# Token mix from PSUM with one scaled copy in a loop over head pairs, and another order of loads and sums in the front

### Which function is being tuned?

```python
def _front(x, c, w_ada, b_ada, g_norm, w_in):
    mod = jnp.dot(jax.nn.silu(c), w_ada) + b_ada
    shift, scale, gate = jnp.split(mod, 3, axis=-1)
    h = _rms(x) * g_norm * (1 + scale[:, None, :]) + shift[:, None, :]
    cols = jnp.einsum('btd,dn->btn', h, w_in)
    return _split(cols), gate
...
def _wkv_scan(S0, r, decay, k, v, kk, a):
    def step(S, inp):
        r_t, d_t, k_t, v_t, kk_t, a_t = inp
        Sk = jnp.einsum('bhij,bhj->bhi', S, kk_t)
        S = S * d_t[:, :, None, :] - Sk[..., None] * (kk_t * a_t)[:, :, None, :] + v_t[..., None] * k_t[:, :, None, :]
        return S, jnp.einsum('bhij,bhj->bhi', S, r_t)
...
def _rwkv(p, z, shift0, S0, mu_shift, w0, w_decay2, a0, w_a2, k_k, k_a, r_k, gn_g, gn_b):
    prev = jnp.concatenate([shift0[:, None, :].astype(p.dtype), p[:, :-1]], axis=1)
    xs = p + (prev - p) * mu_shift
    ...
    w = -jax.nn.softplus(-(w0 + jnp.tanh(wl) @ w_decay2)) - 0.5
    decay = jnp.exp(-jnp.exp(w.astype(jnp.float32)))
    a = jax.nn.sigmoid(a0 + al @ w_a2)
    kk = (k * k_k.reshape(RW_HEADS, RW_HEAD)).astype(jnp.float32)
    kk = kk * lax.rsqrt(jnp.maximum(jnp.sum(kk * kk, -1, keepdims=True), 1e-24))
    k = k * (1 + (a - 1) * k_a.reshape(RW_HEADS, RW_HEAD))
    S, o = _wkv_scan(S0, r, decay, k, v, kk, a)
    ...
    o = o + jnp.sum(r * k * r_k, -1, keepdims=True) * v
    o = o.reshape(B, T, RW_WIDTH) * jax.nn.silu(z)
    return o, S, p[:, -1]
```

### What does the change do?

Pair loop:

- ScalarE makes one scaled copy (mu times the product, shifted by one token) instead of a shifted copy and a scaled one. VectorE reads the unshifted product in PSUM and multiplies it by 1 - mu, in two halves of 260 tokens; the banks are given back after VectorE's read.
- The square of the key is made before the scaled key, and each has its own semaphore.
- Two one-column activations are added: a Ln after the gates, and a Sigmoid ahead of the last gram of a turn.
- VectorE makes the bonus between the two decayed grams W0 and W1, instead of after both.

Front:

- The first panel is asked for when the third quarter of x has landed, the vectors after it; the mask is asked for between panels 1 and 2, on another queue.
- The sums of squares of each pair of tiles go through a full 128-column product of ones that accumulates in banks 6 and 7; the two copies and the second product are gone.
- VectorE adds the pairs of squares ahead of its wait for the vectors.

```diff
-    xs, ps = M.cache[:, 2 * PAN:2 * PAN + KT * T].rearrange("p (k t) -> p k t", t=T), M.rot
+    xs = M.cache[:, 2 * PAN:2 * PAN + KT * T].rearrange("p (k t) -> p k t", t=T)
-    quads, quads_set = sb("quads", P), sem("quads_set")
...
             sp.dma_start(hT[:, 2 * n:2 * n + 2, :], I["x"][:, 2 * n:2 * n + 2, :]).then_inc(x_in[n], 16)
+        sp.wait_ge(x_in[2], 16)
+        load_panel(sp, M, I, 0)
         sp.dma_start(vec[:, 0:NVEC_IN], I["vec"]).then_inc(vec_in, 16)
-        load_panel(sp, M, I, 0)
-        for n in range(4):
+        for n in (0, 1, 3):
             sp.wait_ge(x_in[n], 16)
-        for n in range(1, 3):
-            load_panel(sp, M, I, n)
+        load_panel(sp, M, I, 1)
+        sp.dma_start(hmask[:, :], I["hmask"]).then_inc(hmask_in, 16)
+        load_panel(sp, M, I, 2)
         landed(sp, M, 0)
...
             for h in range(2):
-                last = mm(bank[4 + h][32 * j:32 * j + 32, 0:HT], M.c("ones")[:, 0:32], xs[:, k, F[h]], start=True, stop=True)
-        last.then_inc(sum_mm, 1)
-        pe.wait_ge(part_act, 1)
-        pe.wait_ge(quads_set, 1)
-        mm(bank[6][:, 0:HT], quads[:, :], ps[:, F[0]], start=True, stop=True).then_inc(total_mm, 1)
-        pe.wait_ge(part_dve, 1)
-        mm(bank[7][:, 0:HT], quads[:, :], ps[:, F[1]], start=True, stop=True).then_inc(total_mm, 1)
+                last = mm(bank[6 + h][:, 0:HT], M.c("ones"), xs[:, k, F[h]], start=(j == 0), stop=(j == 3))
+                if j == 3:
+                    last.then_inc(total_mm, 1)
...
             act.dma_start(hT[:, 2 * n:2 * n + 2, :], I["x"][:, 2 * n:2 * n + 2, :]).then_inc(x_in[n], 16)
-        act.dma_start(hmask[:, :], I["hmask"]).then_inc(hmask_in, 16)
         act.wait_ge(c_in, 16)
...
             nc.scalar.activation(xs[:, k, :], xk(k), ACT.Square).then_inc(x_sq, 1)
-        act.wait_ge(sum_mm, 1)
-        nc.scalar.copy(ps[:, F[0]], bank[4][:, 0:HT]).then_inc(part_act, 1)
         for h in range(2):
...
         dve.wait_ge(cst_in, 16)
-        v.tensor_copy(quads[:, :], M.c("sum2")[:, 0:1].to_broadcast([P, P])).then_inc(quads_set, 1)
+        for k, m in PAIRS:
+            dve.wait_ge(x_sq, max(BY_SCALAR.index(n) + 1 for n in (k, m) if n in BY_SCALAR))
+            if m in BY_POOL:
+                dve.wait_ge(x_sq_pool, BY_POOL.index(m) + 1)
+            v.tensor_tensor(xs[:, k, :], xs[:, k, :], xs[:, m, :], ALU.add).then_inc(pair_ok, 1)
         dve.wait_ge(vec_in, 16)
...
         v.tensor_tensor(col("gqk", 0), col("gqn", 0), col("gkn", 0), ALU.mult)
-        for k, m in PAIRS:
-            dve.wait_ge(x_sq, max(BY_SCALAR.index(n) + 1 for n in (k, m) if n in BY_SCALAR))
-            if m in BY_POOL:
-                dve.wait_ge(x_sq_pool, BY_POOL.index(m) + 1)
-            v.tensor_tensor(xs[:, k, :], xs[:, k, :], xs[:, m, :], ALU.add).then_inc(pair_ok, 1)
-        dve.wait_ge(sum_mm, 1)
-        v.tensor_copy(ps[:, F[1]], bank[5][:, 0:HT]).then_inc(part_dve, 1)
         dve.wait_ge(x_rt, 1)
...
-    pxk, tk, ks, pxv, tv = sb("pxk", T + 2), sb("tk", TS), sb("ks", TS), sb("pxv", T + 2), sb("tv", TS)
+    muk, ks, muv = sb("muk", T + 2), sb("ks", TS), sb("muv", T + 2)
...
-    qa_ok = sem("qa_ok")
+    qa_ok, kkq_ok = sem("qa_ok"), sem("kkq_ok")
...
             q.memset(t[:, TS:SS + C], 0.0)
+        q.memset(tV[:, SEQ:SS], 0.0)
         q.memset(rB[:, 1, TD:C], 0.0)
         q.memset(zI[:, NC, TD:C], 0.0)
-        for t in (pxl, pxk, pxv):
+        for t in (pxl, muk, muv):
             q.memset(t[:, 0:1], 0.0)
-        for t in (tl, tk, tv):
+        for t in (tl, ks):
             q.memset(t[:, SEQ:SS], 0.0)
...
             else:
-                pe.wait_ge(v_sb, 2 * i)
+                pe.wait_ge(v_mix, 2 * i)
                 pe.wait_ge(bonus_ok, i)
...
             for h in range(2):
-                pe.wait_ge(k_sb, 2 * i + h + 1)
+                pe.wait_ge(k_mix, 2 * i + h + 1)
                 last = project(w[:, :, P:2 * P], bank[h][:, 0:HT], F[h])
...
             if job in ("S", "V0"):
-                pe.wait_ge(*((r_ok, g + 1) if job == "S" else (v_mix, g + 1)))
+                pe.wait_ge(*((r_ok, g + 1) if job == "S" else (v_mix, 2 * g + 2)))
             b = job_bank(M, g, job)
...
-                pe.wait_ge(v_sb, 2 * NP)
+                pe.wait_ge(v_mix, 2 * NP)
         wide_tiles(pe, nc, M, N_ZA, hT[:, :, W0:T], bank[1:3], range(2))
...
+        def before(mu_t, mu, b, halves_done, ready):
+
+            halves_done(0)
+            a.activation(mu_t[:, 1:HT + 1], b[0][:, 0:HT], ACT.Copy, scale=mu).then_inc(ready, 1)
+            halves_done(1)
+            a.activation(mu_t[:, HT + 1:SEQ + 1], b[1][:, 0:SEQ - HT], ACT.Copy, scale=mu)
+            a.activation(mu_t[:, SS + 1:TS + 1], b[1][:, SEQ - HT:HT], ACT.Copy, scale=mu).then_inc(ready, 1)
+
+        def table_for(function):
+            act.drain()
+            a.activation(M.eps[:, 1:2], M.eps[:, 0:1], function)
+
         def gates(i):
...
             if i > 0:
-                act.wait_ge(k_mix, i)
-            shifted(pxk, tk, col("om_k", i), bank[0:2], lambda h: act.wait_ge(k_mm, 2 * i + h + 1), k_sb)
+                act.wait_ge(k_mix, 2 * i)
+            before(muk, col("mu_k", i), bank[0:2], lambda h: act.wait_ge(k_mm, 2 * i + h + 1), k_sb)
         def key_squares(i):
-            act.wait_ge(k_mix, i + 1)
+            act.wait_ge(k_mix, 2 * i + 2)
             if i > 0:
...
                 act.wait_ge(bd_ok, i)
-            a.activation(kkq[:, :], ks[:, :], ACT.Copy, scale=col("k_k", i))
             a.activation(kk2[:, :], ks[:, :], ACT.Square, scale=col("k_k", i)).then_inc(kk_ok, 1)
+            a.activation(kkq[:, :], ks[:, :], ACT.Copy, scale=col("k_k", i)).then_inc(kkq_ok, 1)
...
             if i > 0:
-                act.wait_ge(v_mix, i)
-            shifted(pxv, tv, col("om_v", i), bank[0:2],
+                act.wait_ge(v_mix, 2 * i)
+            before(muv, col("mu_v", i), bank[0:2],
                     lambda h: act.wait_ge(v_mm, i + 1) if h == 0 else used(act, M, N_KV(i)), v_sb)
...
                 latent_root()
+            elif more:
+                table_for(ACT.Ln)
             grams(g, "K0", "K1")
...
                 a.copy(M.qa[:, 2, :], bank[5][:, 0:NW]).then_inc(qa_ok, 1)
+            if i < NP - 1:
+                table_for(ACT.Sigmoid)
             grams(g, "O")
...
+        def mixed(t, b, om, mu_t, h):
+
+            if h == 0:
+                return stt(t[:, 0:HT], b[0][:, 0:HT], om, mu_t[:, 0:HT], ALU.mult, ALU.add)
+            stt(t[:, HT:SEQ], b[1][:, 0:SEQ - HT], om, mu_t[:, HT:SEQ], ALU.mult, ALU.add)
+            return stt(t[:, SS:TS], b[1][:, SEQ - HT:HT], om, mu_t[:, SS:TS], ALU.mult, ALU.add)
+
         def mix_keys(i):
-            dve.wait_ge(k_sb, 2 * i + 2)
-            v.tensor_copy(pxk[:, SS:SS + 1], col("ss_k", i))
-            v.tensor_copy(M.shc[:, 8 + i, :], pxk[:, SEQ:T + 2:SS - SEQ + TD])
+            ts(muk[:, SS:SS + 1], col("ss_k", i), col("mu_k", i), None, ALU.mult)
             dr()
             if i > 0:
-                dve.wait_ge(kk_ok, i)
-            stt(ks[:, :], pxk[:, 0:TS], col("mu_k", i), tk[:, :], ALU.mult, ALU.add).then_inc(k_mix, 1)
+                dve.wait_ge(kkq_ok, i)
+            dve.wait_ge(k_sb, 2 * i + 1)
+            mixed(ks, bank[0:2], col("om_k", i), muk, 0).then_inc(k_mix, 1)
+            dve.wait_ge(k_sb, 2 * i + 2)
+            v.tensor_copy(M.shc[:, 8 + i, :], bank[1][:, SEQ - HT - 1:HT:TD])
+            mixed(ks, bank[0:2], col("om_k", i), muk, 1).then_inc(k_mix, 1)
...
-            dve.wait_ge(kk_ok, i + 1)
+            dve.wait_ge(kkq_ok, i + 1)
             stt(nb[:, :], kkq[:, :], -1.0, sa[:, 1, :], ALU.mult, ALU.mult)
...
         def mix_values(i):
-            dve.wait_ge(v_sb, 2 * i + 2)
-            v.tensor_copy(pxv[:, SS:SS + 1], col("ss_v", i))
-            v.tensor_copy(M.shc[:, 16 + i, :], pxv[:, SEQ:T + 2:SS - SEQ + TD])
+            ts(muv[:, SS:SS + 1], col("ss_v", i), col("mu_v", i), None, ALU.mult)
             dr()
...
                 dve.wait_ge(gram_mm, len(JOBS) * (i - 1) + JOBS.index("A0"))
-            stt(tV[:, 0:TS], pxv[:, 0:TS], col("mu_v", i), tv[:, :], ALU.mult, ALU.add).then_inc(v_mix, 1)
+            dve.wait_ge(v_sb, 2 * i + 1)
+            mixed(tV, bank[0:2], col("om_v", i), muv, 0).then_inc(v_mix, 1)
+            dve.wait_ge(v_sb, 2 * i + 2)
+            v.tensor_copy(M.shc[:, 16 + i, :], bank[1][:, SEQ - HT - 1:HT:TD])
+            mixed(tV, bank[0:2], col("om_v", i), muv, 1).then_inc(v_mix, 1)
...
                 mix_receptance(i)
-            grams(g, "W0", "W1")
+            grams(g, "W0")
             if more:
                 bonuses(i)
+            grams(g, "W1")
         dr()
```

More of the change, by code:

```diff
@@ L166, in front @@
     M.misc_in, M.kva_in, M.misc_mm = sem("misc_in"), sem("kva_in"), sem("misc_mm")
-    quads, quads_set = sb("quads", P), sem("quads_set")
     c_in, vec_in, cst_in, x_in, hmask_in = sem("c_in"), sem("vec_in"), sem("cst_in"), [sem(f"x_in{i}") for i in range(4)], sem("hmask_in")
```

(4 more changed lines are left out.)

### What does the profiler show before the change?

How to read it: one execution, slowest core, us unless ns; L and a number is a source line. 1 busy time by engine, 2 the same in 40 slices (tenths; PEclk the granted TensorE clock), 3 DMA queues, 4 the chain that set the end, 5 groups by cost and what they waited for, 6 DMA issues and landing times.

```text
span 638.7 us, 18315 instructions; the slowest of 8 cores (626.7 to 638.7 us)
## 1 busy us (share of the span) xinstructions
PE 543.0 (85%) x7278; PEld 449.2 (70%) x7278; DVE 257.0 (40%) x615; ACT 243.2 (38%) x561; POOL 138.1 (22%) x242
## 2 busy tenths in 40 slices
PE   0699988899898888899967799978999898878867
PEld 0367767788787777787865699967754565867667
DVE  0633153435254455544320723663032176344532
ACT  3324245565746555556422121140126533303110
POOL 0100040000000178810017877300001000243300
PEclk9989998999999999999978659989699999789999
DMA  8999347185353707281899622591004483796470
GB/s 205 283 331 308 132 138 269 33 273 131 89 129 100 181 16 167 63 226 20 219 230 328 220 107 83 105 314 64 2 3 131 143 320 99 244 288 242 156 237 22
DMA packets 75043, 106.26 MB, mean 166 GB/s; under 512 B 57560, under 2 KB 58224, under 8 KB 66384
## 3 DMA queue, kind: packets, MB, share of 16 engines
q1 hardware_dynamic: 70816, 91.99, 47.7%
q0 software_dynamic: 2800, 10.85, 5.7%
q10 hardware_dynamic: 1344, 2.27, 1.3%
HBM read 89.99 MB, written 15.10 MB: 165 GB/s over the span
## 4 chain that ended last, share of the span: by engine, by line
PE 67%; issue 11%; DVE 7%; ACT 7%; DMA 4%; DVEq 2%; SPq 1%; ACTq 0%; POOLq 0%
PE bank L530 15%; PE bank L143 11%; PE bank L367 9%; PE bank L1429 3%; DMA ring<-in_panels 2%; PE bank L246 2%; PE bank L1337 2%; PE bank L1365 2%; PE bank L1389 2%; DMA cache<-in_panels 2%; PE bank L576 2%; PE bank L1320 1%; PE bank L1338 1%; PE bank L1299 1%; PE bank L1376 1%
## 5 line engine op out<-in xcount | busy, mean ns | idle before, releaser
L530 PE MATMUL bank<-hT,ring 128*128 128x260 f32 x512 | 116.3, 385 | 4.8 <-ACT pa_sa L739 4.8
L530 PEld LDWEIGHTS bank<-hT,ring 128*128 128x128 f32 x512 | 96.0, 190 | 21.2 <-issue 6.7
L143 PE MATMUL bank<-hT,ring 128*64 128x72 f32 (+1 forms) x1376 | 55.7, 244 | 12.5 <-issue 6.9
L143 PEld LDWEIGHTS bank<-hT,ring 128*64 128x64 f32 x1376 | 51.7, 151 | 18.9 <-issue 18.1
L1071 POOL TENSOR_TENSOR prelude<-prelude,solver_tmp 128x31 f32<-128x31 f32 (+15 forms) x62 | 38.0, 613 | 9.6 <-POOL solver_tmp L1069 1.0
L1069 POOL TENSOR_TENSOR solver_tmp<-prelude 128x31 f32<-128x31 f32 (+15 forms) x62 | 34.6, 557 | 8.9
L1026 POOL DMA_DIRECT2D prelude<-rec_a x1 | 0.6, 592 | 118.8 <-DMA rec_b<-pa_kbT 118.8
L894 DVE TENSOR_TENSOR_SCAN pa_L<-pa_seg,pa_sa 128x521 f32<-128x521 f32 x8 | 10.5, 1315 | 39.0 <-ACT pa_sa L739 39.0
L2028 ACT COPY work<-bank 128x256 f32<-128x256 f32 x18 | 6.6, 373 | 41.8 <-PE bank L367 41.2
L246 PE MATMUL bank<-hT,cache 128*128 128x260 f32 x64 | 17.8, 425 | 3.0 <-DMA cache<-in_panels 2.7
L367 PE MATMUL bank<-pa_zI,pa_tK 64*64 64x128 f32 x288 | 19.6, 275 | 0.6 <-issue 0.5
(11 more groups left out here) (419 smaller groups left out, 1159.2 us busy)
## 6 DMA issues: line engine op xcount, KB each, us to landing
ring<-in_panels SPq DMA_DIRECT2D x57, 1024.0 KB, 8.1
cache<-in_panels SPq DMA_DIRECT2D x4, 1024.0 KB, 8.4
rec_z<-pa_zI SPq DMA_DIRECT2D x8, 288.0 KB, 6.1
rec_b<-pa_kbT SPq DMA_DIRECT2D x8, 288.0 KB
rec_v<-pa_akV SPq DMA_DIRECT2D x8, 288.0 KB, 5.6
rec_w<-pa_kVd SPq DMA_DIRECT2D x8, 288.0 KB, 5.0
hT<-in_panels SPq DMA_DIRECT2D x2, 1024.0 KB, 8.5
cache<-rec_b SPq DMA_DIRECT2D x7, 256.0 KB, 5.1
```

The lines of the kernel that those rows point to most:

```text
L143: last = mm(out[h], w[:, h], rhs, start=start, stop=stop)
L530: last = mm(out, w[:, k, :], hT[:, k, cols], start=(k == 0), stop=(k == KT - 1))
```

### What were the times without the change?

| | us |
|---|---|
| time, median of 3 runs | 645.83 (639.48 to 656.81) |
| the profiled execution's own time | 640.29 |
| its span on the slowest core (core 7) | 638.7 |
| spans of the 8 cores | 626.7 to 638.7 |
| TensorE busy, core 7 | 543.0 (85%) |
| VectorE busy | 257.0 (40%) |
| ScalarE busy | 243.2 (38%) |
| mean granted TensorE clock of the cores | 0.943 to 0.965 |

### What was expected?

The prediction took TensorE to bound the pair loop, busy 26.34 of 28.90 us a steady turn. Gains of 16.5 us (seven turns at 2.35), 1.8 and 1 make 19.3 us off 645.8: 626 us, range 617 to 636.

### What happened to the run time?

Run time went down by 2.9%.

| | before | after |
|---|---|---|
| time, median | 643.35 us (4 runs, 639.48 to 656.81, one added beside the changed kernel) | 622.53 us (4 runs, 619.23 to 644.71) |
| ratio | | 0.9707, 95% interval 0.9624 to 0.9791: faster |
| span of the profiled execution, slowest core | 638.7 us | 617.6 us |
| median span of the eight cores | 631.5 us | 612.2 us |
| TensorE busy on the slowest core | 543.0 us (85%) | 542.7 us (88%) |

TensorE does the same work; what went is its idle time. The ratio and the times given for the experiments are of executions in which neither die (four cores) ran at a lower clock than the other; in two of the experiments, the old mix put back and the square after the scaled key, the profiled execution had such a die, but turn 3, by which they are read, had the full clock on all eight cores.

What follows compares the result with a forecast made beforehand.

Steps and rivals of the forecast that it cites:

- three gaps in TensorE's stream: Pair loop: waits before the key products, norm products and next LoRA products; closing them gains 2.35 us a steady turn.
- The sigmoid's gap: Pair loop: key products wait 0.70 us for a sigmoid behind a late table load; loading at turn's end gains 0.70 us.
- The square's gap: Pair loop: of 1.38 us before the norm products, fewer ScalarE reads, half-width mix and square first gain 1.3 us.
- The bonus: Pair loop: next LoRA products wait 0.46 us for it; making it between the decayed grams gains 0.35 us.
- The first pair: Pair loop, first pair: same chain as in steady turns but without grams that hide it; estimated gain 1.8 us.
- The front: Before the loop: sums come earlier, but the path is the bytes up to the misc panel; about 1 us, perhaps nothing.
- Later stages shift as a whole: After the pair loop: the later stages only move earlier as a whole; no gain of their own was given.
- The sum: Whole kernel: 16.5 us from seven steady turns, 1.8 from the first pair, 1 from the front, 19.3 us in all.
- The way to a slower kernel: Front and loop: adaLN panels 3 us later, square unmoved, lower clock, giving 651 us; slower by over 2%: chance 0.03.

### Why was the prediction right, and where a term was not?

The change made the kernel faster, from a median of 643.35 to one of 622.53 us (ratio 0.9707, 0.9624 to 0.9791). The main cause is that TensorE, which bounds the pair loop, lost nearly all its waiting in each steady turn: such a turn went from 28.88 to 26.46 us, with 26.3 and 26.2 us of TensorE work in it. The pair loop holds 18.8 us of the 19.3 us between the median core spans.

The forecast was 626 us, 617 to 636: gains of 2.35 us a turn from three gaps in TensorE's stream, 1.8 us from the first pair and 1 us from the front.

- **The sigmoid's gap, forecast 0.70 us a turn.** The key products waited for a sigmoid that a table load made late; the load was to move to the end of the turn. It held. From the first LoRA product to the key products TensorE took 3.56 us and takes 2.79 us. With the early table loads alone removed, the key products again waited 0.70 us and the turn was 27.30 us instead of 26.46. The load takes 1.28 us in both places; at the end of the turn nobody waits for it. The Trainium skill, page "ScalarE: Activation LUTs", section "What ACT_TABLE_LOAD costs", gives about 1283 ns for the load, and the trace agrees with its 1.28 us. The same section of the Trainium skill adds a drain of about 1380 ns to every switch, 2.66 us in all. The trace differs, and the measurement decides: on core 7 before the change the sigmoid started at 163.17 us, behind a load from 161.88 us, and where ScalarE was busy until 167.34 us the load started at 167.36 and the exponential at 168.65 us, about 1.3 us for the whole switch.

```profile
163.17 1.58 ACT L739 ACTIVATE pa_sa<-bank,vec 128x260 f32<-128x260 f32 x4
...
166.69 0.65 ACT L806 COPY pa_kbT<-bank 128x256 f32<-128x256 f32 x2 [1.93 <-DVE pa_akT L974]
...
167.36 1.28 ACT L760 ACT_TABLE_LOAD   x1
168.65 0.64 ACT L760 ACTIVATE pa_ex<-pa_L 128x521 f32<-128x521 f32 x1
```

- **The square's gap, forecast 1.3 us.** The norm products waited for the square of the key, behind four ScalarE reads, a mix of all columns and the scaled key. It held: from the key products to the norm products 11.43 us became 10.15 us. Two causes of about equal size had been lumped together: with the old two-copy mix alone put back the turn grew by 0.74 us, with the square alone put after the scaled key by 0.62 us. The sum of the two is all there was: the small products (grams) that TensorE does in between now end only 0.08 us before the norm products start, so little more could have been won here. VectorE's reading of PSUM cost no more than it saved on the path: the half after the last key product takes 0.47 and 0.22 us, where the mix of all columns took 0.76 us. The Trainium skill, page "VectorE: DVE Perf Modes", section "Why PSUM operands drop a tier", says that fp32 with a PSUM operand goes at the plain (1x) rate. The trace agrees in so far as each further column costs the same from either memory: from PSUM 8 columns took 0.22 us and 260 took 0.49 us, 1.07 ns a column, and from the 8 columns to 521 from SBUF, 0.76 us, it is 1.05 ns.
- **The bonus, forecast 0.35 us.** The next LoRA products waited for the bonus, which was to be made sooner. The stretch from the norm products to the next LoRA products shrank by 0.38 us. Of it 0.24 us is the bonus moved between the decayed grams, measured by moving it back alone; the other 0.14 us is about the size of a shorter step from the decayed grams to the bonus products (1.20 us between their starts before, 1.07 us after); which part of the change does that was not isolated.
- **The first pair, forecast 1.8 us: this step failed.** It gave 0.90 us, and by another wait. The forecast took the key's chain to be on the path there because no grams hide it. But TensorE's order for pair 0 puts all the value products (7.18 us) between the key and the norms, so the norms followed them at once in both kernels. What vanished is a wait of 0.88 us that the query products had for the position keys, which VectorE now finishes about 1 us sooner after the norms' start (on core 2 its last addition starts at 91.49 us instead of 92.69, the norms at 91.36 instead of 91.56). With the old mix alone put back that wait and 0.92 us of turn 0 came back. The rest of the idle time there follows TensorE's last receptance product (about 2.0 us) and the bonus (0.55 us). With the norm products of this pair moved ahead of half of its value products the turn was 29.86 us against 29.69.

On core 2, before and after, TensorE's products behind the norms of pair 0 show it:

```profile
91.56 1.09 PE L367 MATMUL bank<-pa_kk,cst 64*64 64x260 f32 x8
93.53 4.23 PE L143 MATMUL bank<-hT,ring 128*64 128x72 f32 x128 [0.88 <-DVE kpe L881]
99.73 0.34 PE L367 MATMUL bank<-pa_rkp,cst 64*64 64x73 f32 x4 [1.97 <-DVE pa_rkp L958]
```

```profile
91.36 1.09 PE L358 MATMUL bank<-pa_kk,cst 64*64 64x260 f32 x8
92.39 4.24 PE L143 MATMUL bank<-hT,ring 128*64 128x72 f32 x128
98.64 0.34 PE L358 MATMUL bank<-pa_rkp,cst 64*64 64x73 f32 x4 [2.02 <-DVE pa_rkp L977]
```

- **The front, forecast 1 us or nothing.** It was nothing that the runs can tell. The sums are there about 4 us sooner (on core 2 the logarithm of the total starts at 18.98 us instead of 23.05), but the first panel is now asked for at 11.28 us instead of 2.92, its successors from 14 us on, and the misc panel at 17.84 us instead of 18.28. The misc products start at 29.5 us in both (median of the cores), the step of the forecast that held: before, the panel was the last thing they waited for on four cores and a tile of h on the other four; after, it is the panel on all eight, and its landing has not moved. With the whole old front under the new loop the time was 621.9 to 626.7 us, the same. The new front has a price in the clock, which no term of the forecast had: TensorE now stands idle for adaLN panels ahead of the misc products, and its first eight of them took 3.5 to 3.8 us on all eight cores (granted clock 0.50 to 0.59 from 27 to 32 us), where six cores took 1.99 us at full clock before. From the start of the misc products to the first LoRA products it is 39.44 to 39.89 us in the six kernels with the new front and 39.08 and 39.35 us in the two with the old one (medians of the cores), a cost of some tenths of a microsecond.

The first misc products of core 0, before and after:

```profile
29.70 1.99 PE L246 MATMUL bank<-hT,cache 128*128 128x260 f32 x8 [1.91 <-DMA cache<-in_panels]
```

```profile
28.86 3.81 PE L243 MATMUL bank<-hT,cache 128*128 128x260 f32 x8 [0.62 <-DMA cache<-in_panels]
```

- **Later stages shift as a whole.** They did: 329.2 us from the last projection product to the end before, 327.8 us after, with 323.9 to 334.5 us on the single cores of the two kernels.
- **The sum.** Forecast were 16.5 us from the seven pairs behind the first, 1.8 us from the first and 1 us from the front, 19.3 us; the medians of the cores gave 17.9, 0.9 and nothing, and the median spans differ by 19.3 us. That the two totals agree is luck: the misses cancel. The excess is in the turns of pairs 4 to 6, which gave 2.7 to 3.3 us each instead of 2.35. Part of it is a wait that no term priced: in turn 5 of core 2 TensorE waited 1.82 us for the receptance's operand before and 1.09 us after. Part is the clock: in turn 6 the mean granted clock was 0.89 to 0.96 on five cores before and 1.00 on all after. In turns 5 and 6 GpSimd works beside the loop; which part of the change, if any, is behind either was not isolated.
- **The way to a slower kernel** was late adaLN panels, a square that stays where it was, and a lower clock. The DMA share from 30 to 57 us was 0.98 (0.99 before). The adaLN panels did come late for their own products: TensorE waited for them 2.8 to 5.0 us in all on every core, where before it was 0.4 to 3.5 us on five cores and nothing to speak of on three. But it did so while the misc panel was still on its way, so the misc products started no later, only slower. The square came earlier. The loop's clock was not lowered by the denser work: in turns 2 to 6 it was 1.00 on all cores. In turn 1 it was 0.94 to 0.95 on six of the eight cores, and 0.94 to 0.96 on seven of them before.

TensorE on core 2 after the change, its waits for adaLN panels:

```profile
21.90 1.07 PE L223 MATMUL bank<-ring,cpad 128*32 128x256 f32 x16 [1.58 <-DMA ring<-in_panels]
...
26.75 1.93 PE L223 MATMUL bank<-ring,cpad 128*32 128x256 f32 x16 [3.24 <-DMA ring<-in_panels]
```

### What carries over to other kernels?

When one engine bounds a loop, list its waits in one steady turn and price the change by those alone: three waits of 0.70, 1.38 and 0.46 us make 2.54 us, and 2.42 us of them went, while 0.8 us less ScalarE work counted only where it stood on the way to one of them. For a first or last turn take the engine's own order anew and see what it does between producer and consumer; the same chain was worth 1.3 us in a steady turn and nothing there, behind 7.18 us of other products. Sums that become ready 4 us sooner are worth nothing if the next consumer also waits for a transfer that has not moved, and waits made for other transfers on the way can cost clock.

### What did the runs show that I had not expected?

The four parts of the loop's change, undone one at a time (old mix, late table loads, square after the scaled key, late bonus), add to 2.44 us of turn 3 against 2.42 us for all together, although two of them act on the same gap: both lie on the chain to the square, and the grams beside that chain ended only 0.08 us before the norm products started. Over turns 0 to 6 they add less well: the sums of the median turns grew by 5.9, 3.6, 3.6 and 1.7 us, together 14.8 of the 16.8 us.

Turn 1 shows why medians of other turns are less steady than turn 3. TensorE's first products of turn 1 took 2.02 us for 16 on core 2 and 1.11 us on core 3, behind the same waits of 2.02 and 0.55 us in both. The granted clock on core 2 was 0.50 from 99.5 to 102 us (the lower of the two levels, 1.2 GHz) and 1.00 on core 3 from 96 to 104 us. Turn 1 took 26.41 us on the two cores at full clock and 27.85 to 28.07 us on the other six, so there the low stretch cost about 1.5 us. What decides between cores with the same waits, the runs do not show.

```profile
99.54 2.02 PE L568 MATMUL bank<-pa_la,pa_wlo 64*64 64x260 f32 x16 [0.55 <-DVE bonus L984]
```

Loading x without the vectors, mask and panel beside it made x usable barely sooner: on core 2 the first squares start at 11.47 us instead of 11.99, the last pair at 14.07 instead of 14.78.
